# Branch merge and output projection of finished rows placed between the score groups of the attention's first passes

## What was changed

The separate third stage is gone. Its work is cut into five jobs (three of 512 rows, two of 256), each of 8 tiles `y` (branch projection, gating, merge) and 8 tiles `o` (output projection, residual), now computed transposed, so that the output is stored as columns and turned on the host. The tiles of the first four jobs are put into odd steps of first passes, from two batches after the batch that finishes the rows: 4 matmuls of 512 columns in a step (8 of 256 for the fourth job). Steps with such a piece take no `values`; the step ahead of them takes those of two steps. Each tile's weights are loaded by GpSimd's queue, from f32 in HBM to bf16, into a ring of 5; gates, residual rows and the windowed branch come the same way. The last job stands behind the last `values`, its weights loaded during the last second pass. Batches hold at most 22 steps instead of 25 (17 batches instead of 15), the ring `LW` has 23 places instead of 26, queries are loaded per unit, and keys are loaded for each pass (4 slots) where they had been kept for both (8 slots). The product with the gate path of the attention moves to VectorE. The diff, cut:

```diff
-        NBMAX = 25
-        RS = 26
-        NK = 8
+        NBMAX = 22
+        RS = NBMAX + 1
+        NK = 4
         NV = 3
+        NWR = 5
...
+        kuse = []
+        for bt in batches:
+            for w in ("A", "B"):
+                for c in range(bt["c0"], bt["c1"]):
+                    chunks[c][w] = len(kuse)
+                    kuse.append((w, c))
...
+        jobs = [dict(t0=0, nt=512), dict(t0=512, nt=512), dict(t0=1024, nt=512), dict(t0=1536, nt=256), dict(t0=1792, nt=256)]
+        NJ = len(jobs)
+        tiles = []
+        for J, jb in enumerate(jobs):
...
+            jb["unit"] = (jb["t0"] + jb["nt"]) // 256 - 1
+            for kind in "yo":
+                for dc in range(8):
+                    tiles.append(dict(J=J, kind=kind, dc=dc, yi=8 * J + dc, items=[]))
+        NTILE = 16 * (NJ - 1)
...
+        t, part = 0, 0
+        for b, bt in enumerate(batches):
+            for i in range(1, bt["n"], 2):
+                if t == NTILE or b < unit_last[jobs[tiles[t]["J"]]["unit"]] + 2:
+                    continue
+                tl = tiles[t]
+                wide = jobs[tl["J"]]["nt"] == 512
+                if wide and tl["kind"] == "o" and part == 0 and i + 2 >= bt["n"]:
+                    continue
+                slot[bt["s0"] + i] = (t, part if wide else None)
...
+                if not wide or part == 1:
+                    t, part = t + 1, 0
+                else:
+                    part = 1
...
+        for b in range(1, nbt):
+            bt, pn = batches[b], batches[b - 1]["n"]
+            n, done = bt["n"], 0
+            for i in range(n):
+                s = bt["s0"] + i
+                if s in slot:
+                    continue
+                ahead = 2 if s + 1 in slot and i + 1 < n else 1
+                upto = min(pn, max(-(-pn * (i + ahead) // n), i + ahead + pn - RS + 1))
+                (av_mid if ahead == 2 else av_end)[s] = [batches[b - 1]["s0"] + v for v in range(done, upto)]
+                done = max(done, upto)
...
+            def load_k(u):
+                w, c = kuse[u]
+                ch, sl = chunks[c], u % NK
+                if u >= NK:
+                    w0, c0 = kuse[u - NK]
+                    if w0 == "A":
+                        e.wait_ge(za_rdy, 2 * chunks[c0]["end"])
+                    else:
+                        e.wait_ge(arg_rdy, chunks[c0]["end"])
...
+            for b, bt in enumerate(batches):
+                if bt["first"]:
+                    load_q(bt["ip"])
+                for s in range(bt["s0"], bt["s0"] + bt["n"]):
+                    ch = chunks[steps[s]["chunk"]]
+                    if s == ch["s0"]:
+                        load_k(ch["A"])
+                    for v in av_mid.get(s, []) + av_end.get(s, []):
+                        if v == chunks[steps[v]["chunk"]]["s0"]:
+                            load_v(steps[v]["chunk"])
...
+                for c in range(bt["c0"], bt["c1"]):
+                    load_k(chunks[c]["B"])
...
         def pool_prog(e):
+            def load_w(t):
+                e.dma_start(out=kc_view(wr[:, t % NWR, :], 8), in_=w_src(t)).then_inc(ld_wr[t % NWR], 16)
...
+            def merge(t):
...
+                e.wait_ge(ev_rdy, tl["items"][-1] + 1)
+                e.tensor_tensor(out=mgv[:, tl["dc"], 0:nt], in0=m[:, a0:a0 + nt], in1=m[:, a0 + nt:a0 + 2 * nt], op=ALU.add).then_inc(mg_rdy, 1)
...
+            for t in range(NTILE):
+                tl = tiles[t]
+                J, dc = tl["J"], tl["dc"]
+                if tl["kind"] == "y":
+                    merge(t)
...
+                else:
+                    jb = jobs[J]
+                    oi = 8 * J + dc
+                    e.wait_ge(ev_rdy, tl["items"][0] + 1)
+                    e.dma_start(out=T.out[dc * 128:(dc + 1) * 128, jb["t0"]:jb["t0"] + jb["nt"]], in_=xt[:, oi % 4, 0:jb["nt"]]).then_inc(st_out[oi % 4], 16)
...
+                load_w(t + NWR)
...
+            def filler(s):
+                t, part = slot[s]
+                tl = tiles[t]
+                bank = Z[:, 7 * 512:8 * 512]
+                wv = kc_view(wr[:, t % NWR, :], 8)
+                if part != 1:
+                    job_here(tl)
+                    e.wait_ge(ld_wr[t % NWR], 16 * (t // NWR + 1))
+                n = tl["items"][-1] if part != 0 else tl["items"][0]
+                if n > 0 and not (tl["kind"] == "o" and part == 1):
+                    e.wait_ge(ev_rdy, n)
...
+                elif tl["kind"] == "y":
+                    ins = branch_sum(bank, wv, tl, part, True)
+                else:
+                    ins = out_sum(bank, wv, tl, range(4 * part, 4 * part + 4))
...
                     first_pass(s, 0)
-                    upto = (prev["n"] * (2 * i + 1)) // (2 * n) if prev else 0
-                    while av < upto:
-                        values(prev["s0"] + av)
-                        av += 1
+                    for v in av_mid.get(s, []):
+                        values(v)
+                    if s in slot:
+                        filler(s)
                     first_pass(s, 1)
                     if i > 0:
                         fold(s - 1)
-                    upto = (prev["n"] * (i + 1)) // n if prev else 0
-                    while av < upto:
-                        values(prev["s0"] + av)
-                        av += 1
+                    for v in av_end.get(s, []):
+                        values(v)
...
+            bank_of = [0, 1, 2, 3, 6, 7]
+            for k in range(16):
+                tl = tiles[NTILE + k]
+                x = bank_of[k % 6]
+                bank = Z[:, x * 512:(x + 1) * 512]
...
+                if tl["kind"] == "y":
+                    branch_sum(bank, last_w(k), tl, 0, True)
+                    branch_sum(bank, last_w(k), tl, 1, False).then_inc(yo_rdy, 1)
+                else:
+                    out_sum(bank, last_w(k), tl, range(8)).then_inc(yo_rdy, 1)
```

More of the change, by code:

```diff
@@ L712, in phase_sb @@
         nbt = len(batches)
+        unit_last = {bt["ip"]: b for b, bt in enumerate(batches) if bt["last"]}
         chunks = []
         for b, bt in enumerate(batches):
+            bt["c0"] = len(chunks)
             for i0 in range(0, bt["n"], 4):
-                m = min(4, bt["n"] - i0)
+                mb = min(4, bt["n"] - i0)
                 s0 = bt["s0"] + i0
-                for s in range(s0, s0 + m):
+                for s in range(s0, s0 + mb):
                     steps[s]["chunk"] = len(chunks)
-                    steps[s]["j"] = steps[s]["kb"] - steps[s0 + m - 1]["kb"]
-                chunks.append(dict(b=b, s0=s0, m=m, lo=steps[s0 + m - 1]["kb"], end=s0 + m))
-        chunks_of = [[c for c in range(len(chunks)) if chunks[c]["b"] == b] for b in range(nbt)]
+                    steps[s]["j"] = steps[s]["kb"] - steps[s0 + mb - 1]["kb"]
+                chunks.append(dict(b=b, s0=s0, m=mb, lo=steps[s0 + mb - 1]["kb"], end=s0 + mb))
+            bt["c1"] = len(chunks)
+        kuse = []
[4 more added lines that the diff above has]
+                    kuse.append((w, c))
         cs_no, base_no = {}, {}
@@ new lines, in phase_sb @@
+        item_at = {it[2]: n for n, it in enumerate(items)}
+        NIT = len(items)
+        for k in range(16):
+            tiles[NTILE + k]["items"].append(NIT + k)
+        av_mid, av_end = {}, {}
+        for b in range(1, nbt):
[9 more added lines that the diff above has]
+                done = max(done, upto)
+            while done < pn:
+                av_end.setdefault(bt["s0"] + n - 1, []).append(batches[b - 1]["s0"] + done)
+                done += 1
@@ L753, in second_pass_banks, with last_w @@
             return Z[:, h * 2048:(h + 1) * 2048]
[L755 to L764 removed]
+        def last_w(k):
+            if k < NWR:
+                return kc_view(wr[:, (NTILE + k) % NWR, :], 8)
+            return kc_view(CS[:].rearrange("p n c -> p (n c)")[:, (k - NWR) * 1024:(k - NWR + 1) * 1024], 8)
@@ new lines, in phase_sb, with last_gg, w_src @@
+        gslot = [(len(kuse) - 4 + i) % NK for i in range(2)]
+        def last_gg(dc):
+            return KT[:, gslot[dc // 4], (dc % 4) * 512:(dc % 4 + 1) * 512]
+        vsrc = T.v_d.rearrange("p (blk c) -> p blk c", c=512)
+        hTb = T.hT.rearrange("d (blk t) -> d blk t", t=128)
+        def w_src(t):
+            src = T.w_br if tiles[t]["kind"] == "y" else T.w_out
+            dc = tiles[t]["dc"]
+            return src.rearrange("(kc p) c -> p kc c", p=128)[:, :, dc * 128:(dc + 1) * 128]
@@ new lines, in load_q, with load_za @@
+            def load_q(ip):
+                if ip >= 2:
+                    bt = batches[unit_last[ip - 2]]
+                    e.wait_ge(arg_rdy, bt["s0"] + bt["n"])
+                e.dma_start(out=QT[:, ip % 2, :].rearrange("p (g t) -> p g t", g=4),
+                            in_=T.qt_d[:, :, ip * 256:(ip + 1) * 256].rearrange("g p t -> p g t")).then_inc(ld_q[ip % 2], 16)
+            def load_za(ip):
+                if 1 <= ip <= 2:
```

(196 more changed lines are left out.)

252 lines of the change are left out of this document (74 added, 178 removed).

## What the kernel has to compute

```python
# x (2, 8192, 1024) f32, d_model 1024, 16 meta rows in a leading 128-row block
xn = rmsnorm(x, norm_w)
qa, ka, va, za, qb, kb, vb, zb, gates = split(xn @ w_in)    # w_in 1024 x 5376
oa = stick_breaking(qa, ka, va)      # 8 heads x 64, over all earlier keys:
#   z = q k^T / 8;  later = sum over keys behind this one of log_sigmoid(-z)
#   w = exp(log_sigmoid(z) + later);  out = w @ v
ob = sliding_window_gqa(qb, kb, vb)  # window 128, sinks, relative bias
y = stack([oa * silu(za), ob * silu(zb)]) @ w_branch        # 2 x (512 -> 1024)
merged = sum over both branches of sigmoid(gates) * y
return x + merged @ w_out                                   # 1024 x 1024
```

## The kernel as it stood

| what | value |
|---|---|
| time, median of 3 runs | 2041.02 us (2033.99 to 2094.29) |
| profiled execution: time, span of the slowest core | 2038.91 us, 2037.1 us |
| spans of the 8 cores | 2014.3 to 2037.1 us |
| busy in the span: PE, ACT, DVE, POOL | 1735.8, 1393.9, 559.5, 240.3 us |
| mean granted clock of TensorE, core 0 | 0.935 of full speed |
| first-pass softplus (L1004): busy, idle before it, 592 instructions | 532.6, 38.3 us |
| second-pass exponential (L1011): busy, idle before it, 592 instructions | 533.8, 32.4 us |
| ScalarE table loads, two in each batch | 1.283 us each |
| first and last start of a first pass on ScalarE (15 in all) | 656.0, 1752.3 us |
| DMA busy share 1500 to 1800 us; 1854 to 1904 us | 0.23; 0.88 |

### Its profile

One profiled execution on the slowest core, in us unless ns is written; L12 is line 12 of the kernel. 1 busy time (PEld: TensorE's weight loads), 2 busy tenths in 40 slices (PEclk: granted clock), 3 DMA queues, 4 the chain that ended last, 5 costly groups with the idle time before them and its releaser, 6 DMA issues. The chain is left out here.

```text
span 2037.1 us, 37508 instructions; the slowest of 8 cores (2014.3 to 2037.1 us)
## 1 busy us (share of the span) xinstructions
PE 1735.8 (85%) x13916; PEld 733.1 (36%) x14064; DVE 559.5 (27%) x822; ACT 1393.9 (68%) x1673; POOL 240.3 (12%) x325
## 2 busy tenths in 40 slices
PE   1899999988996888998898988998989889892587
PEld 1344444423442333343333333333333333332243
DVE  2456666551100113022112021211211312111354
ACT  1456656433332899999999999999999999990000
POOL 0222232312331000000000000000000000000553
PEclk9999999988998798999898899999999999996799
DMA  6754455233443312132113121311311313115982
GB/s 168 220 173 144 135 179 155 70 98 114 149 149 94 119 56 63 56 111 86 55 48 97 32 92 46 93 57 62 99 45 56 101 34 93 40 32 179 300 289 87
DMA packets 160620, 217.80 MB, mean 107 GB/s; under 512 B 12768, under 2 KB 120800, under 8 KB 160320
## 3 DMA queue, kind: packets, MB, share of 16 engines
q1 hardware_dynamic: 142432, 168.18, 27.8%
q0 software_dynamic: 13104, 35.93, 5.0%
q10 hardware_dynamic: 4912, 11.30, 1.5%
HBM read 171.07 MB, written 44.30 MB: 106 GB/s over the span
## 5 line engine op out<-in xcount | busy, mean ns | idle before, releaser
L1004 ACT ACTIVATE b_LW<-b_Z 128x1024 bf16<-128x1024 f32 (+1 forms) x592 | 532.6, 999 | 38.3 <-PE b_Z L811 20.8
L811 PE MATMUL b_Z<-b_QT,b_KT 64*128 64x256 bf16 (+1 forms) x4736 | 444.5, 278 | 133.3 <-ACT b_LW L1004 76.2
L1011 ACT ACTIVATE b_LW<-b_Z 128x1024 bf16<-128x1024 f32 (+1 forms) x592 | 533.8, 975 | 32.4 <-PE b_Z L860 18.2
L811 PEld LDWEIGHTS b_Z<-b_QT,b_KT 64*128 64x128 bf16 x4736 | 159.5, 95 | 385.2 <-issue 370.1
L849 PE MATMUL b_Z<-b_LW,b_cb 128*128 128x512 bf16 (+1 forms) x1102 | 284.2, 370 | 8.5 <-issue 5.4
L960 DVE CAST b_CS<-b_Z 128x512 bf16<-128x512 f32 (+1 forms) x147 | 93.1, 633 | 500.7 <-PE b_Z L840 500.7
L69 PE MATMUL ps<-xwo,wt 128*128 128x512 bf16 x877 | 202.7, 389 | 17.7 <-ACT fo L646 10.2
L880 PE MATMUL b_Z<-b_LW,b_V 128*64 128x256 bf16 (+1 forms) x2368 | 191.4, 292 | 3.4 <-ACT b_LW L1011 2.4
L796 POOL DMA_DIRECT2D oa_d<-b_oo x8 | 6.0, 752 | 1202.5 <-DVE b_oo L984 952.4
L962 DVE TENSOR_TENSOR b_CS<-b_Z,b_base 128x512 bf16<-128x512 f32 x134 | 92.7, 692 | 200.5 <-PE b_Z L840 200.5
L880 PEld LDWEIGHTS b_Z<-b_LW,b_V 128*64 128x64 bf16 x2368 | 113.4, 117 | 70.9 <-issue 68.5
(11 more groups left out here) (86 smaller groups left out, 1223.9 us busy)
## 6 DMA issues: line engine op xcount, KB each, us to landing
b_KT<-kt_d SPq DMA_DIRECT2D x69, 512.0 KB, 4.7
b_V<-v_d SPq DMA_DIRECT2D x69, 512.0 KB, 3.7
xs<-hT SPq DMA_DIRECT2D x15, 2048.0 KB, 13.8
wst<-w_in SPq DMA_DIRECT2D x42, 512.0 KB, 5.7
v_d<-vo POOLq DMA_DIRECT2D x65, 128.0 KB, 3.2
kt_d<-kto POOLq DMA_DIRECT2D x64, 128.0 KB, 2.0
g_d<-fo POOLq DMA_DIRECT2D x64, 128.0 KB, 2.1
f_gg<-g_d SPq DMA_DIRECT2D x4, 2048.0 KB, 16.1
```

The costliest lines, as they stand in the source:

```text
L811: ins = e.matmul(z[:, c0 + lo:c0 + 256], lhsT=KT[rh * 64:(rh + 1) * 64, slot, pp * 512 + j * 128:pp * 512 + (j + 1) * 128], rhs=QT[rh * 64 ...
L1004: e.activation(out=cols(LW[:, s % RS, x * 1024:(x + 1) * 1024], 2, half), in_=cols(first_pass_bank(x), 2, half), func=AF.Softplus).then_in ...
L1011: e.activation(out=cols(LW[:, s % RS, x * 1024:(x + 1) * 1024], 2, half), in_=cols(second_pass_banks(s)[:, x * 1024:(x + 1) * 1024], 2, ha ...
```

## Forecast, written ahead of the run

ScalarE sets the pace up to the third stage, with TensorE becoming the limit of first passes with pieces. About 155 us saved less 61 us of costs gives 94 us gained, hence 1946 us, 8 in 10 between 1908 and 1990 us.

## Timing with the edit

The edit saved 6.5% of the run time.

| | before | after |
|---|---|---|
| median | 2037.53 us (2033.99 to 2094.29, 4 runs) | 1901.26 us (1900.67 to 1909.63, 4 runs) |
| ratio | 1 | 0.9348, 95% interval 0.9321 to 0.9375 |
| spans by core | 2014.3 to 2037.1 us | 1885.7 to 1899.1 us |

The profiled execution after has a span of 1899.1 us on core 3.

A forecast was written before the change was run, and what follows sets the result against it.

The forecast's parts named there:

- What disappears: Third stage behind the attention: its 183.5 us go, the last job returns at 28 us with hand-overs, saving about 155 us.
- Two more batches: Idle time before the activations and 30 table loads make about 7.5 us a batch, so 15 us more.
- Steady steps: First passes: a pair needs 3.98 us of TensorE against 3.84 of ScalarE; 16 us over 112 pairs, rather 20.
- Starts of passes: First passes begin at half clock, double values and a piece between score groups: 2 us on each of 13 batches, 26 us.
- Keys loaded twice are hidden: Key loads double, but a DMA share of 0.28 leaves room and the prefetch of four chunks should hide them.
- TensorE is the limit of the first passes with pieces: In first passes TensorE's 3.98 us a pair exceed ScalarE's 3.84 us, by 0.14 us in each of 112 pairs.
- The slow side: Pieces stall score groups every step: 1.3 us in each of 112 pairs, 146 us more, about 2092 us; chance 0.02.

## Review

### Why the prediction was right in direction and too high

**The main cause** is that 160.6 us disappear behind the attention and 27.9 us come back in it (medians of the cores: 200.2 to 39.6 us, 1178.7 to 1206.6 us). The separate last stage began with 50 us of loads and preparation during which TensorE did nothing (0.08 us busy at a DMA share of 0.88) and then worked for 133 us; seven eighths of that work now stand in first passes, where ScalarE sets the pace and TensorE had room, and no wait of TensorE for their weights shows in the trace. One eighth stays at the end and takes 20 us.

- *What disappears: 155 us forecast.* Measured 160.6. The last job was put at 28 us with its hand-overs and takes 20 us.
- *Two more batches: 15 us forecast.* Batches of 22 steps in the old kernel cost 6.5 us (ratio 1.0032, 1.0018 to 1.0045), 8.7 us in the traces. The forecast took all idle time before ScalarE's activations, 70.7 us, as the price of batches. With two batches more this idle time is 72.8 us (40.5 and 32.3 us, slowest core), only 2.1 us more, and four more table loads of 1.283 us make 5.1 us. Most of the idle time is there however many batches there are.
- *Steady steps, 16 to 20 us forecast.* Against 17 batches of the old order, the 160 steps behind the sixth in the 13 batches with pieces took 12.3 us more (301.0 to 313.3). The size is near, but in part by luck. TensorE's sum for a pair of steps was put at 3.98 us, and the trace after shows 3.93. ScalarE was put at 3.84 us a pair, but its 38.44 us for 21 steps are 3.66 us a pair. By these rows the term would have been 0.32 us for each of 112 pairs, 36 us. In the old order a pair took 3.76 us (301.0 us for 80 pairs), with waits of ScalarE in it that its busy time leaves out. Nor does TensorE's sum alone make the pace: with values issued for two steps at a time between the score groups and no pieces at all, a pair already takes 3.90 us, and those 160 steps 8.8 of the 12.3 us. With three quarters of each piece left out they take 309.9 us, 8.9 us more than in the old order. So the later score group comes too late for ScalarE by the order of the work, and the pieces go into gaps that this order leaves open.
- *Starts of passes: 26 us forecast, 2 us for each of 13 batches. This is the step that failed, and the largest miss.* The first six steps of those 13 batches took 159.1 us with 17 batches of the old order and 164.8 us after the change: 5.7 us, 0.44 us a batch. The price was put on them because a pass begins at half clock and the new work stands there between two score groups, as if all of it would keep ScalarE waiting. But TensorE had room there: it was busy in 133.0 of the 159.1 us in the old order and in 156.9 of the 164.8 us after (mean of the cores), so its idle time fell from 26 to 8 us and took up 18 of the 24 us that it is busy longer. It also spends less time at half clock: 36 us in these steps against 88 us. And work added where that room is gone is not paid at half clock either: with each piece issued twice, these steps took 197.6 us, 0.84 us for each of 39 pieces that need 0.88 us at full clock. At half clock they would need nearly twice that, as the eight matmuls of one step's values do (0.99 us from start to start at a clock of 0.50, 0.56 us at 1.00). The start of the last batch, before and after (answers by windows, core 0 and core 3: stretch, its length, busy us and instructions of PE, weight loads, DVE, ACT and POOL, then granted clock, DMA share, GB/s):

```profile
1752.00:1756.00 4.00, 2.85 (x26) 1.03 (x24) 0.25 (x1) 3.99 (x6) 0.00 (x0) 0.50 0.02 4
1756.00:1760.00 4.00, 3.90 (x38) 1.59 (x35) 1.13 (x2) 2.79 (x4) 0.00 (x0) 0.68 0.00 0
```

```profile
1776.00:1780.00 4.00, 4.00 (x36) 2.48 (x32) 0.00 (x0) 3.19 (x5) 0.00 (x0) 0.57 0.00 0
1780.00:1784.00 4.00, 4.00 (x50) 2.19 (x48) 1.99 (x3) 3.64 (x5) 1.59 (x2) 1.00 0.30 42
```

  The clock reads 0.50 and then 0.68 of full speed before, with TensorE busy 2.85 of the first 4 us; after, TensorE is busy all 4 us and the clock reads 0.57 and then 1.00. By the Trainium skill (TensorE: Matmul & The Clock Gate, section "What's actually happening") the throttled clock is the default and activity releases it; these rows agree. How much of the small price is owed to the shorter half clock, and how much to the idle time, is not shown: no run held the clock and changed the work. The half clock alone does not make the starts cheap. Values in twos without pieces cut it in these steps from 88 to 57 us, and they still took 161.5 us, 2.4 us more. With a quarter of each piece it was 39 us, and they took 156.4 us, less than in either kernel without pieces.
- *Keys loaded twice are hidden.* Right: done alone with 17 batches it changed nothing (1.0035 against 1.0032).
- *TensorE is the limit of the first passes with pieces.* Right for work that is added: with each piece issued twice the kernel took 1993.6 us, 0.84 us more for each piece of 0.88 us. Going the other way, with three quarters of each piece left out (74 us of TensorE's work), it took 1889.9 us, only 14 us less by the ratios. Both belong together: the change stops where the slack ends.
- *The slow side, pieces that stall every score group by 1.3 us,* did not come. Even with the values spread evenly instead, so that a piece and a step of values share a step, the price was 0.28 us a piece: the kernel took 1936.4 us, 30 us more with the same matmuls.

The terms close on the medians of the cores: 200.2 - 39.6 - 27.9, and 3.7 us by which the attention started earlier (651.9 to 648.2 us, behind a stage that the change does not touch; in the other runs it starts between 643.4 and 651.3 us), make 136.4 us. In the forecast's own terms the 27.9 us are 8.7 for batches, 12.3 for steady steps, 5.7 for starts and 1.2 elsewhere, where 61 were forecast (15, 20 and 26): the starts alone make 20.3 of the 33.1 us between them. Told by runs, they are 8.7 for batches, 10.4 for values in twos and 8.1 for the pieces in first passes, and 0.7 in second passes; the order of the values had no term of its own in the forecast. This second split is not sharp, as three quarters of each piece, taken out of the kernel after, give back 11.9 us in the first passes, more than the 8.1 us that all of them add.

### What to carry to other kernels

A trailing stage that waits for its loads is worth more than its busy time when it can be moved into a stage that another engine paces: here 160.6 us went and 27.9 us came back. Of these, 98 us of moved matmuls (an estimate: 112 pieces of 0.88 us) took 8.1 us beyond the run with the values in twos alone, and with three quarters of them left out the first passes were 11.9 us shorter. Fill until the pair of steps on TensorE equals the pacing engine's, and no further, and plan the order within the step: the same matmuls placed otherwise cost 30 us. When work is added to a stretch at half clock in which the engine also idles, do not price it by its half-clock duration: take the idle time off first, and keep in mind that a busier engine can shorten the stretch.

### What the runs showed of the hardware

- TensorE's half clock followed how its work was laid out, not only how much there was: 131 us in stretches that begin in the attention with 17 batches of the old order, 94 us with the values in twos and the same matmuls, 73 us after the change with a quarter of the pieces and 68 us with all of them. Less half clock did not mean less time where ScalarE set the pace.
- 69 more key loads of 512 KB, which raised the attention's DMA share from 0.23 to 0.34, changed nothing measurable. With all loads of the change the share is 0.61, and behind the first key load of the attention two transfers stand out on the last chain of core 3: a load of gates, 7.4 us from its issue, for which VectorE waits 2.3 us, and a load of V, 6.4 us, for which TensorE waits 3.1 us. What either costs the kernel was not tried.
- Where TensorE had room in its stretch at half clock, the stretch did not set the price of more work: 24 us more of busy time in the first six steps of 13 passes took 5.7 us.
